# Value writes moved from ScalarE's DMA queue to the queue engine's, and the first query weights held behind tile 15 of x

**Profile.** How to read it: one execution, slowest core, us unless ns; L and a number is a source line. 1 busy time by engine, 2 the same in 40 slices (tenths; PEclk the granted TensorE clock), 3 DMA queues, 4 the chain that set the end, 5 groups by cost and what they waited for, 6 DMA issues and landing times.

```text
span 987.5 us, 16595 instructions; the slowest of 8 cores (977.8 to 987.5 us)
## 1 busy us (share of the span) xinstructions
PE 945.0 (96%) x5604; PEld 468.2 (47%) x5604; DVE 441.9 (45%) x942; ACT 397.3 (40%) x753; POOL 171.5 (17%) x253
## 2 busy tenths in 40 slices
PE   3959999999999999999999999999999999999998
PEld 1534555555557774444444444444444444444443
DVE  4627774666765557666894122112441112211111
ACT  4526767666568883456881111111111111111000
POOL 1433352333430012111210000010110000010000
PEclk9988999999999999999999999999999999999999
DMA  9996524331349899000500455365593434547451
GB/s 232 183 248 174 132 57 101 73 95 35 112 78 195 215 250 248 13 1 1 86 1 3 83 86 85 63 105 101 109 143 100 73 62 80 86 78 126 107 128 54
DMA packets 67667, 103.78 MB, mean 105 GB/s; under 512 B 27904, under 2 KB 39296, under 8 KB 65408
## 3 DMA queue, kind: packets, MB, share of 16 engines
q0 software_dynamic: 28496, 50.96, 32.8%
q1 hardware_dynamic: 22048, 47.43, 15.0%
q10 hardware_dynamic: 17040, 4.33, 2.0%
HBM read 141.08 MB, written 12.58 MB: 156 GB/s over the span
## 4 chain that ended last, share of the span: by engine, by line
PE 91%; DMA 6%; issue 1%; ACT 1%; DVE 1%; POOL 0%; ACTq 0%; DVEq 0%; POOLq 0%
PE psall L313 89%; DMA v_scr<-arena 3%; DMA arena<-xt 2%; PE psall L316 2%; ACT arena L324 1%; DVE arena L331 1%; POOL arena L359 0%; DVE arena L342 0%; DVE arena L336 0%; ACTq L359 0%; DVE arena L353 0%; DVEq L209 0%; ACTq L209 0%; DVE arena L346 0%; POOLq L256 0%
## 5 line engine op out<-in xcount | busy, mean ns | idle before, releaser
L313 PE MATMUL psall<-arena 128*128 128x512 bf16 (+5 forms) x5284 | 934.8, 337 | 38.9 <-DMA arena<-xt 15.5
L313 PEld LDWEIGHTS psall<-arena 128*128 128x128 bf16 x5284 | 448.1, 100 | 503.1 <-issue 70.4
L324 ACT ACTIVATE arena<-psall 128x512 bf16<-128x512 f32 (+4 forms) x350 | 226.6, 670 | 311.8 <-PE psall L313 285.2
L331 POOL TENSOR_TENSOR arena<-arena 128x256 f32<-128x256 bf16 (+5 forms) x192 | 125.3, 664 | 335.8 <-DVE arena L342 151.5
L324 ACT ACTIVATE arena<-arena 128x512 f32<-128x512 f32 (+6 forms) x306 | 129.3, 439 | 115.2 <-DVE arena L331 60.9
L331 DVE TENSOR_TENSOR arena<-arena,psall 128x512 bf16<-128x512 f32 x88 | 60.5, 688 | 238.9 <-PE psall L313 235.0
L331 DVE TENSOR_TENSOR arena<-psall,arena 128x512 f32<-128x512 f32 (+1 forms) x128 | 86.6, 687 | 147.3 <-PE psall L313 142.7
L342 DVE SCALAR_TENSOR_TENSOR arena<-psall,arena 128x128 bf16<-128x128 f32 (+1 forms) x358 | 106.9, 360 | 42.6 <-ACT arena L324 30.9
L346 DVE TENSOR_REDUCE arena<-arena 128x4 f32<-128x512 bf16 x80 | 53.8, 681 | 49.6 <-ACT arena L324 49.1
L331 DVE TENSOR_TENSOR arena<-arena 128x1024 bf16<-128x1024 bf16 (+3 forms) x86 | 58.6, 683 | 34.5 <-ACT arena L324 23.8
L362 POOL DMA_DIRECT2D arena<-w_gu_t x22 | 16.5, 753 | 289.9 <-PE psall L313 289.9
(11 more groups left out here) (15 smaller groups left out, 17.8 us busy)
## 6 DMA issues: line engine op xcount, KB each, us to landing
arena<-w_gu_t POOLq DMA_DIRECT2D x22, 1024.0 KB, 8.6
arena<-w_in_t SPq DMA_DIRECT2D x12, 1024.0 KB, 11.0
arena<-w_d_t POOLq DMA_DIRECT2D x8, 1408.0 KB, 17.2
arena<-xr SPq DMA_DIRECT2D x4, 2048.0 KB, 11.9
outT<-arena SPq DMA_DIRECT2D x32, 256.0 KB, 3.5
arena<-xs SPq DMA_DIRECT2D x14, 512.0 KB, 5.3
arena<-xt POOLq DMA_DIRECT2D x5, 1024.0 KB, 12.8
v_scr<-arena ACTq DMA_DIRECT2D x32, 128.0 KB, 3.7
```

What stands on the lines that cost most here:

```text
L313: P.op("pe", lambda e: e.matmul(out, lhsT=lhsT, rhs=rhs, start=start, stop=stop), r, w, max(0.056, 0.003 + size(out) / 2400))
L324: P.op("act", lambda e: e.activation(out=out, in_=in_, func=func, **kw), r, w, 0.18 + 0.00085 * size(out))
L331: P.op(eng, lambda e: e.tensor_tensor(out=out, in0=in0, in1=in1, op=op), r, w, dcost(eng, size(out), per))
```

**Old kernel.**

| what | value |
|---|---|
| time, median of 3 runs | 987.11 us (986.93 to 988.92) |
| the profiled execution's own time | 989.08 us |
| its span (slowest core, core 5) | 987.5 us |
| spans of the cores 0 to 7 | 985.0, 979.3, 979.7, 981.7, 980.5, 987.5, 982.2, 977.8 us |
| TensorE busy, core 5, whole span | 945.0 us, 96% |
| TensorE busy in the 44 us from 40 to 84 us, core 0 | 36.75 us, granted clock 0.92 |
| the same, core 5 | 32.03 us, granted clock 0.84 |
| TensorE busy in the 36 us from 84 to 120 us, cores 0 and 5 | 35.79 and 36.00 us |
| DMA share in 40 to 84 us, cores 0 and 5 | 0.96 and 0.89 |

**Computes.**

```python
def parallel_mixer(xn, ...):                 # xn = rms_norm(x), (2, 8192, 1024)
    proj = xn @ w_in                         # (B, S, 3072)
    q, k, v, u = jnp.split(proj, [1536, 2048, 2560], axis=-1)
    q = rope_partial(rms_norm(q.reshape(B, S, 3, 4, 128), q_norm_g), cos, sin) * 128 ** -0.5
    k = rope_partial(rms_norm(k.reshape(B, S, 4, 128), k_norm_g), cos, sin)
    # three dilated causal windows (128, 1), (512, 4), (2048, 16), merged by their denominators
    attn = ...
    pooled = pool_mixer(u, pool_w, pool_scale)
    return jnp.concatenate([attn, pooled], -1) @ w_out

h = x + parallel_mixer(...)
h = h + memory_cross_attention(...)          # 256 memory tokens
h = h + (silu(hn @ w_gate) * (hn @ w_up)) @ w_down
```

**Patch.** The write of a value tile to the DRAM scratch is issued by the queue engine in place of ScalarE. The load of the first query chunk (chunk 3, two halves of 1 MB) depends on tile 15 of x having landed, in place of tile 11; the loads behind it on the queue engine keep their own conditions.

```diff
             def f():
                 ACT(vst[i], psb[bk], AF.Copy, [("ps", bk), ("rr", T % 8)], [("vst", i)], scale=st(RR, T % 8))
-                DMA("act", v_dram[:, T * 128:(T + 1) * 128, :].rearrange("h t d -> t h d"),
+                DMA("sp", v_dram[:, T * 128:(T + 1) * 128, :].rearrange("h t d -> t h d"),
                     vst[i].rearrange("p (h d) -> p h d", h=4), [("vst", i)], [("vd", T)])
             at(slot + 1, f)
...
-                ("k", 8): [lambda: load_w(3, 0, r=[("x", 11)]), lambda: load_w(3, 1, r=[("x", 11)])],
+                ("k", 8): [lambda: load_w(3, 0, r=[("x", 15)]), lambda: load_w(3, 1, r=[("x", 15)])],
                 ("k", 11): [lambda: load_w(4, 0), lambda: load_w(4, 1)],
```

**Effect.** The edit saved 0.97% of the run time.

The changed kernel takes 978.43 us (median, 977.87 to 979.4) against 987.11 us for the kernel before beside it. The ratio on record is 0.9903, with a 95% interval of 0.9885 to 0.9921; the quotient of the two medians, 0.9912, lies inside it. Now and then a run of any kernel is slow by 5 per cent or more (here one of the four of the kernel before, 1081.12 us), and the medians and ratios in this document leave such runs out. The span of the slowest core falls from 987.5 to 976.7 us, and the slowest core is now core 1, no longer core 5.

A forecast was written before the change was run, and what follows sets the result against it. TensorE was taken as the bound, starved behind ScalarE's value writes. Removing 14.8 us puts core 5 at 973 us, but slowest core 0 comes to about 976; 2 us given back makes 978, 8 in 10 between 971 and 986.

The forecast's parts named there:

- 12.0 us of waiting: Core 5, first 80 us: TensorE waits 1.30 and 10.67 us behind ScalarE; 12.0 us of waiting is removable.
- 2.85 us of lower clock: Core 5, after TensorE's wait: 24 matmuls take 6.91 us where the same stretch takes 4.06; 2.85 us is removable.
- The 24 matmuls: TensorE on core 5, after its 10.67 us wait: 24 small matmuls take 6.91 us, against 4.06, at a lower clock.
- the 973 worked out: Core 5's whole span: removing 14.8 us of waiting and lower clock would give 973 from 987.5 us.
- a write waits for the one four earlier: ScalarE's value writes, first 80 us: four semaphores make it wait 15.3 us, besides 3.6 us in issuing one.
- core 0 as the one to set the end: Core 0, at 985.0 us, idles 7.25 us between 40 and 84 us; at a similar rate it comes to about 976.
- 2 us for weights that come too late for their scaling: Query weights land near 74 us, their scaling is placed around tile 12, near 70 us; 2 us is given back.
- The other way: Writes queue behind held weights; late weights' scaling blocks ScalarE 15 us; about 990 us. Chance of any slower result 0.09.

**Why the prediction was right, and where it was not.**

**The main cause.** ScalarE was held 12 to 19 us, by the core, by issuing its own value writes, 512 packets of 256 B each, on a queue that drained slowly beside weights and x, and TensorE starved behind it. Issued from the queue engine, with nothing else changed, the writes hold no compute engine and the kernel takes 0.987 of the time (976.02 us). With only the weight hold (the first query weights wait for tile 15 of x in place of 11) it takes 0.997. The gain is the move; the hold adds none that these runs show.

**Where TensorE stood.** The forecast was 12.0 us of waiting and 2.85 us of lower clock on core 5, 14.8 in all, to be removed in 40 to 84 us. Both went: TensorE is busy 44.00 of 44 us at a granted clock of 1.00, where it was 32.03 at 0.84, and between the same transposes it wins 15.1 us. The 24 matmuls that the forecast called small are one tile's eight small ones and sixteen of 128x512; the sum does not hang on it. Stage 1 (the projections, up to its last transposes) ends only 12.2 us sooner on that core (290.07 to 277.90 us), for two reasons. This execution was already 1.3 us behind at 55 us, and its wait of 0.98 us for x at 26.35 us lies before the first value write. Behind 84 us 1.7 us are lost, of which 1.18 is the new wait for VectorE near 111 us and the rest small pieces. The span of core 5 came to 971.1 us against the 973 worked out, but 4.2 us of that were won behind stage 1, where the forecast had nothing.

**The step that failed: why ScalarE waited.** The prediction said that a write waits for the one four earlier, having four semaphores. It generalized from the profiled core. On core 5 the waits are indeed for a write (15.3 us), but on core 1 the same stall is one piece of 13.7 us whose last 6.05 us are an issue that does not end. With 20 semaphores the kernel kept 0.998 of its time: one issue took 11.65 us where a free one takes 0.37. The semaphores were only the first of two barriers in the same place. The forecast survived because the change took ScalarE out of both. Had the change been "more semaphores", the same argument would have put the kernel at 979 to 982 us; it took 987.36.

What stands behind both barriers is the shape of the writes: cut as 1 KB packets, still issued by ScalarE with four semaphores and weights not held, they gave 0.990 (in an order of the scratch that the gathers here cannot use). Weights landed as late as before (18.4 against 17.7 us), so it was not their bytes alone. The Trainium skill, in "DMA: Bandwidth & Descriptors", section "Issuing engines are not separate DMA queues", says that issuing from several engines saves only the sequencer's time to start a DMA, "which is usually small relative to the DMA itself". The transfers do share the engines, as the landings show, but the issue was not small here (up to 11.65 us on core 5), and whose program it stands in was worth 1.3%.

Why the same 256 B packets pass better from the queue engine can be read from packet counts. On two queues they move one for one: before, 177 packets of the writes went beside 178 of weights in 4 us, a third of what one tile's write needs. On one queue with the weights, with the move alone, 495 of 625 packets in the same stretch were small ones, and the writes landed in 10.6 us (core 2) against 18.7 (core 5; 7.3 with both changes). The Trainium skill, in "DMA: Bandwidth & Descriptors", section "Queues, rings and completion order", states that a DMA engine goes round the queues and takes a packet from each; the equal counts agree with that. No run separates this from the weights' going out later in both kernels (45.7 and 51.5 us, before 38.4), though later weights alone, the hold, gave only 0.997. How many packets a queue holds before an issue blocks was not measured.

**The slowest core.** The forecast reached 978 us by taking core 0 as the one to set the end, with its own idle time removed (976), and adding 2 us. Core 0 came to 970.1 us. Its stage 1 ended 9.1 us sooner, as forecast, but it also spent 5.8 us less behind stage 1 (698.0 to 692.3 us). Core 1 lost there part of what it had won: its stage 1 ends 7.0 us sooner, the rest takes 697.1 us in place of 692.7, and it sets the end at 976.7. The 978 was also added up from spans, and a run's time is 1.4 us above its longest span (978.07 against 976.7). So 978 against a measured 978.43 is right in mechanism and partly lucky in its last step.

**What was given back.** The forecast took 2 us for weights that come too late for their scaling, around tile 12 near 70 us. The size was near, the place was not. On core 5 ScalarE waits 1.2 us for them, and TensorE sees none of it before 84 us; it loses 1.7 us behind that. Between 95 and 275 us it waits 1.18 us or more for VectorE on every core with the hold (both changes, or the hold alone), 0.54 or 0.55 with the move alone, and not at all in the kernels whose query weights go out at 38 to 39 us. The wait grows with how late the weights go out (45.7 us with the move alone, 48 us or later with the hold); why VectorE is late there was not followed. With the move alone stage 1 ends at 276.6 us (median), and with the hold added at 277.9: what is given back is about 1.3 us, and that comparison puts it to the hold. The times themselves, with intervals that overlap (0.983 to 0.991 and 0.989 to 0.992), don't part the two.

**The other way.** It was feared that value writes would jam behind held weights on the one queue engine and the late scaling would block ScalarE. The longest issue of a value write there was 0.50 us on core 5 and 1.61 us on the worst core, and no wait of ScalarE for a write is left.

**What to carry to other kernels.**

A DMA issue is an instruction of the engine that issues it. Before a compute engine on the critical path is given many writes in small packets, look in its timeline for issues that take microseconds in place of 0.37, on more than one core: a wait for a semaphore and a long issue are the same jam, and adding semaphores only turns one into the other (0.998 here). Move the issue to an engine with nothing else to do (0.987), or cut the transfer into fewer, larger packets (0.990, here in a kernel whose gathers were not adapted to it); either alone took the whole stall.

**What the runs showed that was not expected.**

The granted clock dips once in the attention stage on some cores, and which ones changes from one profiled execution to the next: cores 0 and 5 before, 1 and 2 after. Core 1 after the change, in stretches:

```profile
340.00:360.00 20.00, 17.63 (x255) 0.91 1.04 237
```

and in its timeline ahead of it, a wait of 1.46 us for ScalarE:

```profile
346.96 9.26 PE L313 MATMUL psall<-arena 128*128 128x64 bf16 x116 [1.46 <-ACT arena L324]
```

In these two executions a core with the dip spends 696.5 to 698.0 us behind stage 1, one without it 692.0 to 695.8. The dip is not the whole reason: with the move alone core 2 spent 698.4 us there without one. These few us, up to half the size of the change, help decide which core sets the time; nothing in this change aims at them. In the runs of the kernel before beside the experiments each of the eight cores was the slowest at least once, so a forecast that rests on one core of one execution carries this spread.
